# Waits on the matmuls: in the attention stage, the last wait ahead of each group moves from an instruction of its own onto the group's first matmul

**Trace summary.** How to read it: one execution, slowest core, us unless ns; L and a number is a source line. 1 busy time by engine, 2 the same in 40 slices (tenths; PEclk the granted TensorE clock), 3 DMA queues, 4 the chain that set the end, 5 groups by cost and what they waited for, 6 DMA issues and landing times.

```text
span 1054.6 us, 16388 instructions; the slowest of 8 cores (1043.5 to 1054.6 us)
## 1 busy us (share of the span) xinstructions
PE 966.9 (92%) x6032; PEld 483.1 (46%) x6032; DVE 473.8 (45%) x854; ACT 398.7 (38%) x648; POOL 212.8 (20%) x166
## 2 busy tenths in 40 slices
PE   1359998998888889999999999999999999999998
PEld 1124444565555644444444544444444444444443
DVE  1117756666666832222224753344334344334333
ACT  3147887766656822222226741111111111111110
POOL 3004234000100024434324461011501070000000
PEclk9969999999998889999999999999999999999999
DMA  9985926676585691010119771040404040000113
GB/s 177 169 160 109 198 70 163 136 138 164 89 168 156 172 140 40 21 40 21 41 64 228 267 180 61 1 80 16 145 1 80 1 120 1 1 1 21 79 62 160
DMA packets 61341, 103.85 MB, mean 98 GB/s; under 512 B 4304, under 2 KB 40272, under 8 KB 61264
## 3 DMA queue, kind: packets, MB, share of 16 engines
q0 software_dynamic: 31856, 32.25, 21.5%
q1 hardware_dynamic: 29408, 70.56, 20.9%
HBM read 122.45 MB, written 12.58 MB: 128 GB/s over the span
## 4 chain that ended last, share of the span: by engine, by line
PE 80%; DMA 8%; ACT 4%; DVE 3%; issue 3%; POOL 1%; another core or an unknown queue 1%; SPq 0%; DVEq 0%; ACTq 0%; POOLq 0%
PE ps_all L661 21%; PE ps_all L645 21%; PE ps_all L550 11%; PE ps_all L509 4%; PE ps_all L429 4%; DMA arena<-x 4%; DMA arena<-w_ada 3%; PE ps_all L595 3%; PE ps_all L623 3%; PE ps_all L592 3%; PE ps_all L433 3%; PE ps_all L470 2%; ACT arena L735 2%; PE ps_all L571 1%; DMA arena<-wfn_b 1%
## 5 line engine op out<-in xcount | busy, mean ns | idle before, releaser
L645 PE MATMUL ps_all<-arena 128*128 128x512 bf16 x1024 | 223.6, 379 | 0.0
L661 PE MATMUL ps_all<-arena 128*128 128x512 bf16 x1024 | 223.5, 379 | 0.0
L799 ACT ACTIVATE arena<-ps_all 128x512 f32<-128x512 f32 x128 | 76.3, 597 | 336.4 <-PE ps_all L645 334.6
L661 PEld LDWEIGHTS ps_all<-arena 128*128 128x128 bf16 x1024 | 100.0, 98 | 121.0
L645 PEld LDWEIGHTS ps_all<-arena 128*128 128x128 bf16 x1024 | 100.3, 98 | 120.2
L1033 DVE SCALAR_TENSOR_TENSOR arena<-ps_all,arena 128x512 bf16<-128x512 f32 x128 | 88.5, 692 | 138.9 <-ACT arena L799 138.9
L1049 DVE TENSOR_TENSOR arena<-ps_all,arena 128x512 f32<-128x512 f32 x128 | 88.5, 692 | 122.4 <-PE ps_all L661 122.4
L550 PE MATMUL ps_all<-arena 128*128 128x512 bf16 x512 | 118.1, 385 | 0.0
L1133 POOL TENSOR_TENSOR arena<-arena 128x1024 bf16<-128x1024 f32 x32 | 75.3, 2363 | 113.6 <-PE ps_all L661 73.4
L735 ACT ACTIVATE arena<-ps_all 128x1280 bf16<-128x1280 f32 (+1 forms) x64 | 77.5, 1210 | 44.9 <-PE ps_all L470 43.3
L429 PE MATMUL ps_all<-arena 128*128 128x512 bf16 (+1 forms) x288 | 71.4, 396 | 16.7 <-DMA arena<-w_in 14.9
(11 more groups left out here) (110 smaller groups left out, 998.6 us busy)
## 6 DMA issues: line engine op xcount, KB each, us to landing
arena<-x SPq DMA_DIRECT2D x50, 512.0 KB, 7.8
arena<-w SPq DMA_DIRECT2D x32, 512.0 KB, 3.6
arena<-w_ada POOLq DMA_DIRECT2D x12, 1024.0 KB, 12.9
arena<-w POOLq DMA_DIRECT2D x32, 256.0 KB, 8.4
out<-arena SPq DMA_DIRECT2D x16, 512.0 KB, 2.7
arena<-w_in POOLq DMA_DIRECT2D x14, 512.0 KB, 23.4
scr_rows<-arena SPq DMA_DIRECT2D x32, 128.0 KB, 2.8
arena<-scr_rows SPq DMA_DIRECT2D x16, 256.0 KB, 3.0
```

Source lines behind the costliest of these rows:

```text
L645: ins = e.matmul(bank(n % 4), lhsT=W1q[qt % 2][:, kc, fc * 128:(fc + 1) * 128], rhs=h2T[:, kc, tb * 512:(tb + 1) * 512], start=(kc == 0), ...
L661: ins = e.matmul(bank(4 + n % 4), lhsT=aTq[i % 2][:, fc, tl * 128:(tl + 1) * 128], rhs=W2q[qt % 2][:, fc, hc], start=(fc == 0), stop=(fc = ...
L799: e.activation(out=sqf[n % 2], in_=bank(n % 4), func=AF.Square).then_inc(s_sqf)
```

**Starting point.**

| what | us |
|---|---|
| time, median of 3 runs | 1055.92 (1055.33 to 1057.68) |
| time of the profiled execution | 1056.18 |
| its span, slowest core (core 5), first to last instruction | 1054.6 |
| spans of the other cores | 1043.5 to 1052.0 |
| attention stage on core 5 | about 182 to 382 |

**Task.**

```python
h = _rmsnorm(x, norm1_w[l]) * (1.0 + scale1) + shift1
z = h @ w_in[l] + b_in[l]
q, k, v, u, g_a, g_b = jnp.split(z, split_pts, axis=-1)
q = _rmsnorm(q, q_norm_w[l])      # per head of 64
k = _rmsnorm(k, k_norm_w[l])
y_na = _neighbourhood_attention(q, k, v, rpb[l]) @ w_na_out[l]
y_fn = _fourier_mix(u) @ w_fn_out[l] + b_fn_out[l]
merged = jax.nn.sigmoid(g_a) * y_na + jax.nn.sigmoid(g_b) * y_fn
x = x + gate1 * (merged @ w_o[l])
h2 = _rmsnorm(x, norm2_w[l]) * (1.0 + scale2) + shift2
x = x + gate2 * (jnp.square(jax.nn.relu(h2 @ w_mlp_in[l])) @ w_mlp_out[l])
```

**Change tried.** The waits move onto matmuls.

All of it is in `pe_program`, between `scores` and the loop over the items. No matmul, transfer, order of work or other engine's program changes, and each wait keeps its semaphore and value. What changes is what holds the wait, and where a group has two waits, sometimes which comes first.

- `scores`: `s_ex` is carried by the group's first matmul, `s_S5` by the tenth.
- the product with V: `s_P` (the probabilities) is carried by the first matmul; the wait for the accumulator (`s_fin`, every fourth item) stays an instruction and now comes first.
- `V` part 0 and `Z`: the wait for the spare bank is carried.
- `T`, `X` and `att_tp`: the wait for their input is carried by the first matmul (`s_xs`, `s_mA`, `s_fin`); the wait for the spare bank stays an instruction and now comes first.
- `m`: both stay instructions.

`spare_free` becomes `emptied`, which returns the semaphore and the value instead of waiting.

```diff
-        def spare_free(e, key):
-
-            n = BEG[key]
-            if n >= 3:
-                old = AT[n - 3]
-                if old in EVA:
-                    e.wait_ge(s_mA, EVA[old])
-                else:
-                    e.wait_ge(s_mD, EVD[old])
+        def emptied(key):
+
+            old = AT[BEG[key] - 3]
+            return (s_mA, EVA[old]) if old in EVA else (s_mD, EVD[old])
...
-                if i >= 1:
-                    e.wait_ge(s_ex, i)
                 for u in range(nt):
                     for t in range(2):
                         jj = u if t == 1 or nt == 4 else (u - 1) % 5
                         pr = slice(64 * t, 64 * t + 64)
-                        if t == 1 and jj == 4:
-                            e.wait_ge(s_S5, i - 7)
                         ins = e.matmul(PS_all[:, pos(t, jj):pos(t, jj) + 128],
                                        lhsT=kT[pr, hp, (c1 - jj) * 128:(c1 - jj + 1) * 128],
                                        rhs=qT[pr, hp, lp * 128:(lp + 1) * 128], start=True, stop=True)
+                        if u == t == 0 and i >= 1:
+                            ins._wait_ge(s_ex, i)
+                        if t == 1 and jj == 4:
+                            ins._wait_ge(s_S5, i - 7)
...
-                e.wait_ge(s_fin, 2 * lp + 2)
-                spare_free(e, key)
+                e.wait_ge(*emptied(key))
...
+                    if hp == 0:
+                        ins._wait_ge(s_fin, 2 * lp + 2)
...
-                    e.wait_ge(s_xs, 2 * (9 + M) + 2)
-                    spare_free(e, f)
+                    if BEG[f] >= 3:
+                        e.wait_ge(*emptied(f))
...
+                            if k == t == 0:
+                                ins._wait_ge(s_xs, 2 * (9 + M) + 2)
...
-                        spare_free(e, key)
                     for kc in range(4 * part, 4 * part + 4):
...
+                        if kc == 0 and BEG[key] >= 3:
+                            ins._wait_ge(*emptied(key))
...
-                    e.wait_ge(s_mA, EVA[("V", M, t, 1)])
-                    spare_free(e, f)
-                    e.matmul(spare(f), lhsT=frow[0][x], rhs=Vb[2 * t], start=True, stop=False)
+                    e.wait_ge(*emptied(f))
+                    e.matmul(spare(f), lhsT=frow[0][x], rhs=Vb[2 * t], start=True,
+                             stop=False)._wait_ge(s_mA, EVA[("V", M, t, 1)])
...
-                    spare_free(e, f)
+                    e.wait_ge(*emptied(f))
                     mod2(spare(f), f[1]).then_inc(s_mu)
...
-                    spare_free(e, f)
                     for g in range(4):
...
+                        if g == 0:
+                            ins._wait_ge(*emptied(f))
...
-                e.wait_ge(s_P, it // 2 + 1)
                 if h % 4 == 0 and lp >= 1:
                     e.wait_ge(s_fin, 2 * (lp - 1) + h // 4 + 1)
...
+                    if jj == 0:
+                        ins._wait_ge(s_P, it // 2 + 1)
```

**Predicted.** No engine is full: a ring of TensorE, ScalarE and VectorE bounds the attention stage, so handover cost matters. Gains 3.6 + 1.4 + 0.7 + 0.7 = 6.4 us, 1055.92 - 6.4 = 1049.5 us; range 1043.5 to 1056.5 us.

**Outcome.** Change in run time: -0.36%.

The changed kernel took 1051.58 us in the median of 5 runs (1050.47 to 1052.37); in the same session the kernel before took 1055.33 us (median of 5, 1053.41 to 1057.68). The ratio is 0.9964, with a 95% interval from 0.9948 to 0.9979: faster, by 3.8 us where 6.4 had been forecast. Both lie inside the range and both short of the point. In some executions of either kernel a part of the cores runs at a lower clock and takes longer; ratios and means here leave these out.

What follows compares the result with a forecast made beforehand.

Steps and rivals of the forecast that it cites:

- the probabilities' waits: The 128 `s_P` waits before the product with V: priced at nothing, since taken while the previous group's matmuls run.
- The inner wait: The `s_S5` wait inside a scores group of ten: carried, it saves 0.09 us in each of 40 groups, 3.6 us.
- Blocking handovers: 18 attention-stage places on the chain where TensorE really waits and the wait becomes carried: 0.08 us each, 1.4 us.
- two waits: 4 places on the chain with two waits of which the first blocks: asking the bank first saves 0.18 each, 0.7 us.
- waits met too late: Ten chain places where fulfilled waits lie open behind the wait inside the scores: 0.7 us gained, bounds 0 and 1.0.
- The exponential's share: 7 scores groups on the chain waiting behind the exponential, at 0.08 us each, within the 1.4 us for waits that block.
- what the stage gives up moves everything behind it forward by the same amount: From 382 us to the end TensorE waits once, 0.9 us, so the attention stage's whole saving reaches the end.
- Rival 1: Larger gain, because the chain undercounts savings over the whole attention stage: 11.6 us, or 1044.3 us; chance 0.14.
- Rival 2: Gain taken back or not done: compiler returns waits as instructions (1055.9 us), or other waits absorb it; chance 0.14.
- its second form: Saved time in the attention stage goes into other waits; with two thirds lost, 1053.8 us or more; chance 0.08.
- Rival 3: Carried waits hold back weight loads, 0.10 us in some 130 groups: 13 us lost, 6.4 gained, 1062.5 us; chance 0.12.

Runs made afterwards that it cites:

- inner_only: Kernel before with only the wait for the fifth block (`s_S5`) carried by the tenth scores matmul; ratio 0.9979 to the kernel before, 2.2 us faster.
- all_but_inner: Changed kernel with the `s_S5` wait inside the scores as an instruction again, all else carried; ratio 0.9984 to the kernel before, 1.7 us faster.
- exp_only: Kernel before with only the 63 waits for the exponential (`s_ex`) carried; ratio 0.9999 to the kernel before.
- x_first: Changed kernel with SyncE's loads of w2 all issued behind the loads of x for the output projection; 1046.88 us, ratio 0.9954 to the kernel before.

**Why the prediction was right, and where it was too large.**

**What a wait costs.** The local prices were met, but for one detail: 0.05 us behind a releaser (0.06 said) in place of 0.14 and 0.24, the scores group in 0.51 us (0.50 said), 0.082 us saved in it (0.09 said), 135 waits left, the probabilities' waits worth next to nothing. VectorE's own carried wait was the right row to price TensorE's by. The detail: load and matmul start together, with no 0.03 between them.

**The inner wait, the largest term, was sized too large.** The step was 40 groups on the chain x 0.09 = 3.6 us. The runs show 2.4 (alone) to 3.5 (on top of the rest) in the stage and 3.0 in the mean core span. A part is the price: the mean over all groups is 0.082, which makes 3.3. It is below 0.09 because 40 of the 448 groups of before run at half clock, where the time from the first to the tenth matmul falls only from some 0.43 to 0.40 us, against 0.375 to 0.286 in the others. Whether the rest, between 3.3 and the measured values, is the scatter of one profile or a count that is too high stays open; with the whole change the chain passes 33 or 34 groups in place of 39, with inner_only still 39. For a place at half clock, before and after both have 0.73 us, at 335.62 and 335.01. The granted clock of that stretch, 333 to 343 us before (core 5) and 332.9 to 340 after (core 2):

```profile
333.00:343.00 10.00, 6.63 (x97) 4.97 (x96) 6.99 (x14) 5.66 (x6) 0.00 (x0) 0.60 0.52 139
```

```profile
332.90:340.00 7.10, 5.23 (x75) 3.71 (x72) 4.97 (x10) 3.85 (x4) 0.00 (x0) 0.50 0.49 131
```

The page's slices of 26 us flatten it; I had read 0.73 in the earlier trace rows and used 0.59 from the earlier trace rows for all forty.

**The other terms.** Blocking handovers 1.4, two waits 0.7 and waits met too late 0.7, 2.8 together, gave 2.0 alone (all_but_inner) and 3.1 on top of the inner wait (5.5 - 2.4). The exponential's share, 7 x 0.08 = 0.6 us, and exp_only's 0.6 agree, but 0.6 is no more than what two profiles of one kernel can differ by. Order alone, put at 0.4 before its run, came out at 1.1 in the stage and 0.6 in the mean core span. For the whole stage 6.4 was said and 5.5 came, nearly nine tenths.

**The step that failed: what the stage gives up moves everything behind it forward by the same amount.** From the MLP on it is true, 446.9 to 447.0 us everywhere. Between the stage and the MLP it is not: 223.8 us or 225.5 by the clock with which the merge begins, and up to 2.4 more where the output projection waits for x. In the earlier trace rows the core had waited for 0.9 us in all that stretch, and that one core and execution was read as the rule. A merge at half clock shows no wait, and the page's slices hide it: core 5 of before, the very core that was read, is one of the two with 163.81, and its output projection took 62.09. From 384 us it has this:

```profile
384.00:386.00 2.00, 2.00 (x6) 0.71 (x5) 0.80 (x2) 1.26 (x2) 0.00 (x0) 0.50 1.18 312
```

Time is that of the slowest of 8 cores, so each such bit counts when it falls on that core. The mean core span moved by 4.6 us, the measured times by 3.8 and 4.3. What I first held against the change, that it makes the stretch behind the stage 2 us longer, fell with the repeated profiles: that comes and goes with both kernels. Merge and output projection together take 225.1 us in the mean over the cores of five profiles with the whole change (x_first left out) and 224.6 over eight without it, so a cost of about half a microsecond there can't be excluded.

**The rivals.** Rival 1, a gain of 11.6 us: no; the stage gave 5.5, and of the 4.6 us saved inside the groups 2.4 to 3.5 reached it. Rival 2: not given back as instructions, but its second form, a part absorbed by other engines, fits the stage, where one seventh of the sum is missing and not two thirds. Rival 3, weight loads held back: dead, by the 0.21 us of L570 and by 768 waits for nothing. On the rule of the Trainium skill ("TensorE: Matmul & The Clock Gate", Step-by-step: what each phase is for), that a load is pulled ahead of matmuls in flight when its rows of the array are free or it goes to the background buffer: the trace agrees (401.14 against 401.36), and a fulfilled wait was no third condition in any of these runs.

**Open.** Whether the two parts together bring more than their sum: by the stage 1 us more, by the mean core span 0.8 less, so neither is shown. Whether a gain is absorbed more than a loss. What decides whether a core begins the merge at half clock. That TensorE "meets" VectorE and ScalarE is argued: on the chain of the stage, in the mean over eight cores and two profiles, TensorE's matmuls fell from 113.7 to 104.4 us, VectorE rose from 19.6 to 22.2, and transfers from 8.0 to 11.3; a run with a shorter VectorE or ScalarE step was not made.

One wait in the stage stands neither in the prediction nor in what is told above. On some cores, of either kernel, a group of modulation vectors waits for its load of `w_ada`, 0.3 to 2.7 us a core on none to four of the eight cores of a profile. Core 0 of after:

```profile
PE ps_all L367 <- DMA arena<-w_ada: 2.4, 2, 1.4
```

In the mean over the cores it is 0 and 0.1 us in the profiles of before, 0.6 and 0.1 in those of after, 0.3 in inner_only and in all_but_inner, so it takes 0.3 off the gain that each of these two shows and is a part of the scatter.

**What to carry to other kernels.**

Where an engine is the last to arrive in a round, let its first instruction carry the wait that comes last, and ask the one that is sooner fulfilled first: 0.09 us a blocking wait here, about 0.1 for one asked needlessly behind it; waits that matmuls already hide, such as the 128 here, bring next to nothing. Of what was saved in each scores group, half to three quarters reached the stage; count on such a share and not on the whole. A chain is one core in one execution: before a term is built on "behind this all stays the same", look at that stretch on all cores and in two profiles, its clock too. And before two parts of a change are weighed against each other by one profile each, look at how far two profiles of one kernel lie apart (here up to 0.7 us in a stage of 192), and at the spans of all executions.

**What the runs showed of the hardware.**

- A wait instruction on TensorE is recorded with 51 ns, but a second, fulfilled one behind it costs 0.12 us in the mean inside a scores group; behind matmuls of 512 columns 768 of them cost nothing that shows (merge 162.12 us with and without).
- A wait carried by a matmul is placed on its weight load, and load and matmul both start 0.05 us behind the end of the releaser (335.01 against 334.96).
- TensorE was granted half its clock for a few rounds around 332 to 343 us and, on 2 to 7 of the 8 cores, at the merge's first matmuls (0.50, that is 1.2 GHz): 1.69 us a core. How many cores it hits differs from one execution to the next of the same kernel.
